# Gate logits as split products by token, and another order of splits and turns in the norm stages

### What does this kernel compute?

```python
def _rmsnorm(x, g):
    xf = x.astype(jnp.float32)
    y = xf * lax.rsqrt(jnp.mean(xf * xf, axis=-1, keepdims=True) + EPS)
    return (y * g.astype(jnp.float32)).astype(x.dtype)

def _mixer_odd(h, w_in, b_f, w_out):            # forgetting attention
    z = h @ w_in
    ...
    zf = z[..., 3 * hd:]                        # 16 gate logits per token
    return _fox_attention(q, k, v, zf, b_f) @ w_out

def _fox_attention(q, k, v, zf, b_f):
    logf = jax.nn.log_sigmoid(zf.astype(jnp.float32) + b_f.astype(jnp.float32))
    c = jnp.cumsum(logf.transpose(0, 2, 1), axis=-1)
    ...

# mLSTM mixer
    gates = proj[..., 2 * A_QK + 2 * A_V:].astype(jnp.float32) + b_gate.astype(jnp.float32)
    i_log = gates[..., :A_HEADS]
    f_log = jax.nn.log_sigmoid(gates[..., A_HEADS:])
```

### What does the change do?

The gate logits are now made like the other token products: ScalarE and VectorE split the 16 gate columns into `zw_hi` and `zw_lo` at the head of the norm stage, and TensorE forms, for each of two token tiles and eight blocks of 128 rows, three products with 128x128 token blocks as the standing weights and 16 moving columns. The padding to 32 columns, the selection matrix, and the regrouping products (`z_by_token`) with their copy are gone. In the norm stage ahead of the forgetting-attention, mLSTM and relative-position projections, VectorE's `lo_upto(p + 1)` moves from between the first two turns to between the second tile's `post` and `pre`. In the program's first norm stage, ScalarE does both first turns ahead of `hi_upto(p + 1)`.

```diff
-GATES = {FOX: 0, MLSTM: 3}
+GATES = {FOX: 0, MLSTM: 2}
-        zw = sb("zw", [P, KB, 32])
-        by_32 = sb("by_32", [P, 32])
-        z_rows = junk[:, 0:S]
+        zw = sb("zw", [P, KB, 16])
+        zw_hi = sb("zw_hi", [P, KB, 16], F32R)
+        zw_lo = sb("zw_lo", [P, KB, 16], F32R)
...
-            const(nc.gpsimd.memset(zw[:, :, 16:32], 0.0))
...
                     if ahead.get("loads") == MLSTM:
-                        pool.wait_ge(gates_made, GATES[FOX] + 1)
+                        pool.wait_ge(zw_split, 2)
...
@@ scalar engine, norms(s)
+                if s.get("loads") in (FOX, MLSTM):
+                    act.wait_ge(zw_landed, 32 * (1 + (s["loads"] == MLSTM)))
+                    nc.scalar.copy(zw_hi[:, :, :], zw[:, :, :]).then_inc(zw_split, 1)
...
                     else:
-                        turn(s, 0)
+                        turn(s, 0, 1)
                         hi_upto(p + 1)
-                        turn(s, 1)
@@ scalar engine, proj(s)
                 elif form == "gates":
                     act.wait_ge(gates_made, GATES[m] + 1)
-                    linked()
-                    nc.scalar.copy(z_rows, ps[:, b0, 0:S]).then_inc(z_rows_made, 1)
-                    act.wait_ge(gates_made, GATES[m] + 2)
-                    done = nc.scalar.copy(z[:, :, :], ps[:, b0 + 1, 0:32].rearrange("p (t c) -> p t c", t=T))
+                    done = nc.scalar.copy(z[:, :, :], ps[:, b0:b0 + 2, 0:16])
                 elif form == "sums":
-                    act.wait_ge(gates_made, GATES[m] + 3)
+                    act.wait_ge(gates_made, GATES[m] + 2)
@@ vector engine, norms(s)
+                if s.get("loads") in (FOX, MLSTM):
+                    dve.wait_ge(zw_split, 2 * (s["loads"] == MLSTM) + 1)
+                    nc.vector.tensor_tensor(zw_lo[:, :, :], zw[:, :, :], zw_hi[:, :, :].bitcast(F32),
+                                            ALU.subtract).then_inc(zw_split, 1)
...
                 else:
-                    post_tile(post, 0)
-                    pre_tile(s, 0)
-                    turn(s, 0)
-                    lo_upto(p + 1)
-                    turn(s, 1)
-                    post_tile(post, 1)
-                    pre_tile(s, 1)
-                    turn(s, 2, 3)
-                    lo_upto(p + RING - 1)
+                    for t in range(T):
+                        post_tile(post, t)
+                        if t == 1:
+                            lo_upto(p + 1)
+                        pre_tile(s, t)
+                        turn(s, 2 * t, 2 * t + 1)
                     again = steps[steps.index(s) + 5]
...
-                nc.vector.reduce_sum(by_32[:, :], ident[:, :].rearrange("p (g c) -> p c g", g=4), AX_X)\
-                    .then_inc(by_32_made, 1)
@@ tensor engine
-            def z_by_token(m, b0):
-
-                pe.wait_ge(by_32_made, 1)
-                pe.wait_ge(z_rows_made, 1 + (m == MLSTM))
-                for t in range(T):
-                    ins = nc.tensor.matmul(ps[:, b0 + 1, 16 * t:16 * t + 16], z_rows[:, t * P:(t + 1) * P],
-                                           by_32[:, 0:16], start=True, stop=True)
-                ins.then_inc(gates_made, 1)
...
                 if form == "gates":
-                    pe.wait_ge(consts_made, N_CONST)
-                    pe.wait_ge(zw_landed, 32 * (1 + (m == MLSTM)))
-                    for n, (first, xs) in enumerate(itertools.product((0, 4), (xt_hi, xt_lo))):
-                        for g in range(4):
-                            ins = nc.tensor.matmul(ps[32 * g:32 * g + 32, b0, 0:S], zw[:, first + g, :],
-                                                   xs[:, first + g, :].bitcast(F32), start=n == 0, stop=n == 3)
+                    pe.wait_ge(zw_split, 2 * (1 + (m == MLSTM)))
+                    for t in range(T):
+                        for kb in range(KB):
+                            ins = three(ps[:, b0 + t, 0:16], *x_blocks(kb, t), zw_hi[:, kb, :], zw_lo[:, kb, :],
+                                        kb == 0, kb == KB - 1)
                     ins.then_inc(gates_made, 1)
...
-                                if kb == 1 and steps[steps.index(s) - 1]["form"] == "gates":
-                                    z_by_token(m, 4 - b0)
```

More of the change, by code:

```diff
@@ L21 @@
-import itertools
 from contextlib import ExitStack
@@ L64 @@
 O_BLOCK = {SWA: 4, FOX: 0, REL: 0}
-GATES = {FOX: 0, MLSTM: 3}
+GATES = {FOX: 0, MLSTM: 2}
 LF_STEPS = 4
 MAX_REL_1 = 256
-N_CONST = 29
+N_CONST = 28
 N_ONES = 5
@@ L315, in program @@
         aug_made = sem("aug_made")
-        z_rows_made = sem("z_rows_made")
-        by_32_made = sem("by_32_made")
+        zw_split = sem("zw_split")
         lf_step = sem("lf_step")
@@ L512, in gate_columns @@
             def gate_columns(m):
-                pool.dma_start(zw[:, :, 0:16], rows(IN_W[m], 0, KB, IN_COL[m, "z"], 16)).then_inc(zw_landed, 16)
+                pool.dma_start(zw[:, :, :], rows(IN_W[m], 0, KB, IN_COL[m, "z"], 16)).then_inc(zw_landed, 16)
                 bias = A["fox_b_f"][0] if m == FOX else A["a_b_gate_2"][0]
@@ L816, in proj @@
                     act.wait_ge(gates_made, GATES[m] + 1)
-                    linked()
-                    nc.scalar.copy(z_rows, ps[:, b0, 0:S]).then_inc(z_rows_made, 1)
+                    done = nc.scalar.copy(z[:, :, :], ps[:, b0:b0 + 2, 0:16])
+                elif form == "sums":
                     act.wait_ge(gates_made, GATES[m] + 2)
-                    done = nc.scalar.copy(z[:, :, :], ps[:, b0 + 1, 0:32].rearrange("p (t c) -> p t c", t=T))
-                elif form == "sums":
-                    act.wait_ge(gates_made, GATES[m] + 3)
                     done = nc.scalar.copy(c_rows[:, :], ps[:, b0, 0:S])
```

### What does the profiler show before the change?

How to read it: one execution, slowest core, us unless ns; L and a number is a source line. 1 busy time by engine, 2 the same in 40 slices (tenths; PEclk the granted TensorE clock), 3 DMA queues, 4 the chain that set the end, 5 groups by cost and what they waited for, 6 DMA issues and landing times.

```text
span 1688.6 us, 24045 instructions
## 1 busy us (share of the span) xinstructions
PE 1585.2 (94%) x9356; PEld 1371.9 (81%) x9356; DVE 1050.3 (62%) x1242; ACT 822.9 (49%) x985; POOL 40.4 (2%) x63
## 2 busy tenths in 40 slices
PE   7999895899999999999999998978999989899998
PEld 6888794688888888779788887867888879688887
DVE  6566778666667566654566665655566664565665
ACT  5444544555445444544654444543544444654443
POOL 6000000000000000000000000000000000000000
PEclk9999996999999999999999998999999999999999
DMA  8565551265656565455265554535555555155652
GB/s 269 175 207 178 171 152 61 79 221 174 199 174 198 176 200 176 171 175 175 75 198 191 175 198 138 192 108 161 188 180 193 187 172 190 51 173 177 200 175 97
DMA packets 197254, 284.86 MB, mean 169 GB/s; under 512 B 8817, under 2 KB 149137, under 8 KB 197185
## 3 DMA queue, kind: packets, MB, share of 16 engines
q1 hardware_dynamic: 193488, 271.09, 49.0%
q0 software_dynamic: 3552, 12.28, 2.2%
q10 hardware_dynamic: 144, 0.52, 0.1%
HBM read 282.81 MB, written 1.05 MB: 168 GB/s over the span
## 4 chain that ended last, share of the span: by engine, by line
PE 83%; DVE 9%; ACT 5%; issue 2%; DMA 1%; DVEq 0%; POOL 0%; ACTq 0%; POOLq 0%
PE ps L1508 39%; PE ps L1594 21%; PE ps L1597 11%; PE ps L1498 5%; PE ps L1552 3%; DVE mx L1184 2%; DVE w_lo L994 2%; ACT shared L855 1%; PE ps L1528 1%; ACT w_hi L625 1%; PE ps L1809 1%; DVE xn L1016 1%; DVE xt L1053 1%; ACT junk L660 1%; DMA gain<-in_norm_g_dram 1%
## 5 line engine op out<-in xcount | busy, mean ns | idle before, releaser
L994 DVE TENSOR_TENSOR w_lo<-raw,w_hi 128x2048 fp32r<-128x2048 f32 x257 | 587.8, 2292 | 374.3 <-ACT w_hi L625 374.3
L625 ACT CAST w_hi<-raw 128x2048 fp32r<-128x2048 f32 x257 | 488.5, 1905 | 114.3 <-PE ps L1508 52.4
L1594 PE MATMUL ps<-xt,w_hi 128*128 128x512 f32 x1536 | 418.2, 394 | 0.0
L1594 PEld LDWEIGHTS ps<-xt,w_hi 128*128 128x128 f32 x1536 | 265.9, 189 | 38.2
L1597 PEld LDWEIGHTS ps<-xt,w_lo 128*128 128x128 f32 x1536 | 235.5, 189 | 32.4
L1597 PE MATMUL ps<-xt,w_lo 128*128 128x256 f32 x1536 | 244.1, 281 | 0.0
L1508 PE MATMUL ps<-xt,w_hi 128*128 128x256 f32 x1600 | 227.6, 285 | 3.7 <-DVE w_lo L994 3.3
L1508 PEld LDWEIGHTS ps<-xt,w_hi 128*128 128x128 f32 x1600 | 207.8, 192 | 7.6 <-DVE w_lo L994 6.0
L1508 PE MATMUL ps<-w_hi,ht_hi 128*128 128x512 f32 x528 | 163.9, 391 | 0.0
L1508 PE MATMUL ps<-w_lo,ht_hi 128*128 128x512 f32 x528 | 163.2, 390 | 0.0
L1508 PE MATMUL ps<-w_hi,ht_lo 128*128 128x512 f32 x528 | 163.2, 390 | 0.0
(11 more groups left out here) (208 smaller groups left out, 1375.8 us busy)
## 6 DMA issues: line engine op xcount, KB each, us to landing
raw<-in_ffn_w_gate_dram SPq DMA_DIRECT2D x132, 512.0 KB, 4.0
raw<-in_ffn_w_up_dram SPq DMA_DIRECT2D x132, 512.0 KB, 5.0
raw<-in_ffn_w_down_dram SPq DMA_DIRECT2D x132, 512.0 KB, 4.2
raw<-in_fox_w_in_dram SPq DMA_DIRECT2D x24, 512.0 KB, 4.6
raw<-in_a_w_in_dram SPq DMA_DIRECT2D x24, 512.0 KB, 4.5
raw<-in_w_kv_dram SPq DMA_DIRECT2D x16, 512.0 KB, 4.8
raw<-in_ab_w_in_dram SPq DMA_DIRECT2D x14, 512.0 KB, 4.8
gain<-in_norm_g_dram POOLq DMA_DIRECT2D x12, 512.0 KB, 4.1
```

The lines of the kernel that those rows point to most:

```text
L625: nc.scalar.copy(w_hi[slot][:, :], raw[slot][:, :]).then_inc(hi_made, 1)
L994: nc.vector.tensor_tensor(w_lo[slot][:, :], raw[slot][:, :], w_hi[slot][:, :].bitcast(F32), ALU.subtract).then_inc(lo_made, 1)
L1594: nc.tensor.matmul(ps[:, GU_LOOP + b, :], w_hi[slot][:, col[b]], xt[:, kb, :], start=kb == 0, stop=False)
```

### How long did it take before?

| what | value |
|---|---|
| median of three runs | 1692.83 us (1690.3 to 1693.21) |
| the profiled execution's own time | 1690.3 us |
| its span | 1688.6 us |
| mean granted TensorE clock | 0.974 of full speed |
| TensorE matmul busy | 1585.2 us (94%) |
| VectorE busy | 1050.3 us (62%) |
| ScalarE busy | 822.9 us (49%) |
| chain that ended last | PE 83%, DVE 9%, ACT 5% |
| gate products, two mixers (L1699) | 64 records, from 733.76 and from 1057.92 us |
| the two regrouping products of a mixer (L1672) | 4 records, 0.51 us |
| granted clock, 714.0 to 733.6 us | 0.79 |

### What was predicted before the run?

TensorE was taken to set the pace, with short waits for VectorE and ScalarE, so added time stays. Gates +3.6, norm stages +1.9 and start +2.2 us sum to +7.7 us: 1700.5 us, range 1695 to 1705.

### Did it help?

New time over old: 1.0093, so slower.

The changed kernel takes 1707.33 us (median; 1705.95 to 1709.83), beside 1691.95 us for the kernel before. The ratio is 1.0093, with a 95% interval from 1.0076 to 1.011: 15.4 us slower, where 7.7 were forecast, and outside the range of 1695 to 1705.

A forecast was written before the change was run, and what follows sets the result against it.

The forecast's parts named there:

- A narrow product costs its weight load: Gate products: with 16 columns the weight load remains, so 0.095 us each, beside 0.103 us for 128-column products.
- The way to no slowdown: Gates and norms: 16-column products near 0.05 us, later slack absorbs norm shifts, 1694 us; chances: same 0.08, faster 0.04.
- The term of the gates: Gate logits of two mixers: 2.8 us before, 4.6 us after, +1.8 us for each mixer, +3.6 us in all.
- The clock behind the gates: Gate products and the products behind them: the prediction named no clock fall and added no time for one.
- The start: First norm stage: cast and split of the second weight piece end at 20.7 instead of 18.5, +2.2 us.
- The norm stages: Ahead of three projections: later split delays transposes, +0.8 us for forgetting attention and mLSTM, +0.3 us relative-position; +1.9 us.

### Why was the prediction wrong in size?

**The main cause.** The 48 gate products of 16 columns in each of two mixers cost most of the loss: with them alone changed, the kernel takes 11.6 us more (ratio 1.0079, from 1.0058 to 1.01). About half of it is the products' own time, the other half the clock of TensorE, which falls to 1.2 GHz during them and stays low for 6.8 us, into the next projection. When the same products stream 128 columns instead of 16, the clock stays at 2.4 GHz there and the loss is 3.9 us (ratio 1.0028, from 1.0018 to 1.0038). By the mean clocks of all executions (an estimate: span times one minus the mean clock), the 16-column form loses 6.3 us more to the clock than the kernel before and the 128-column form 2.4 us less, and the rest of the time is 6.5 us longer in both.

**A narrow product costs its weight load: right, 0.016 us low.** The prediction said that a product of 16 columns still pays for its weight load, and put it at 0.095 us. It takes 0.111 us, and 0.111 us with 128 columns too, so up to there the count of loads, not of columns, is the price. The way to no slowdown that the prediction named, near 0.05 us for a product, falls with it. The Trainium skill, "TensorE: Matmul & The Clock Gate", section "LDWEIGHTS (loading the stationary operand)", gives the time of a load as its columns divided by 1.2, in ns; for 128 columns that is an estimate of 107 ns. The trace's 111 ns for a product agrees with it.

**The term of the gates: mis-sized twice.** The forecast was 2.8 us replaced by 4.6, +1.8 us for a mixer. The old part was nearer 2.5 us: 1.95 us from 733.68 (an estimate of when the last wide product's turn was over) to 735.63, and 0.5 us for the regrouping. The 0.35 us of idle that the forecast added is that of the weight loads; the matmuls had no hole there (14.00 us busy of the 14.00 from 733.3). The new part is 48 x 0.111 = 5.3 us. That makes +2.8 us for a mixer, and with 128 columns in each product the casts of weight pieces come 3.1 and 2.7 us later across the two groups.

**The clock behind the gates: missing, and the largest part of the miss.** The sum kept the gate products and every product behind them at full clock, and so put this term at nothing. With the gate products alone changed, the casts of the weight pieces come 6.0 and 5.9 us later across the two mixers' gates. That is some 3 us for each mixer above the products' own time. In the changed kernel TensorE was busy without a hole up to the fall (4.30 of 4.30 us), so the busy share did not foretell the fall; only the change of the columns removed it. Behind the old form, which streamed 256 columns in each product, the granted clock was 1.00 for the 14 us from 733.3.

**The start: the delay right, what it set off missing.** The forecast was +2.2 us, for the cast and split that come after one more turn. That is near what the new order costs when GpSimd's selects are cut down (1.9 us, in the trace and in the medians). With the selects it is 6.7 us in the trace (the second group of pieces is used at 34.5 instead of 27.9 us; 0.5 us of it arose ahead of the stage), and 4.1 us in the total with this order alone, with an interval from 1.9 to 5.1 us that doesn't rule out 2.2. The later split falls into the time of the selects and takes 3.97 us instead of 2.29; VectorE's norm products behind it come late as well; TensorE waits 2.5 us and then 1.2 us, and the clock falls to half at 25.4 us for 3.4 us. The step of the start that failed is that the split was moved in time at its old duration, with no look at what else ran then. The Trainium skill, "SBUF — State Buffer", section "SBUF: two separate sides", says that a VectorE operation with two SBUF inputs and a GpSimd operation that reads SBUF take turns on one pair of ports, and that the later one waits for the whole instruction. The split reads two SBUF tiles, and the trace agrees: 3.97 us beside the selects, 2.29 us without them, and beside them it ends 2.15 us behind the end of the select that had started first.

**The norm stages: one delay seen, another overlooked.** The forecast was that the transposes come 0.8 us later ahead of forgetting attention and of the mLSTM mixer, and 0.3 us ahead of the relative-position mixer. With the order of the norm stages alone changed they come 0.6 us later ahead of forgetting attention, 0.6 us later ahead of the mLSTM mixer (counted from the end of its post-norm) and 0.1 us later in the relative-position stage. What the forecast left out is the third split of that stage: its own call was dropped, so it moved behind four norm products of VectorE, and TensorE waits 1.76 us for it at the next projection, where it did not wait before. The median of the kernel with this order alone is 2.1 us longer, with an interval from 0.7 us shorter to 4.9 us longer, so that the forecast's +1.9 us agrees in part by luck: at the same mean clock of 0.974 the kernel is some 4 us longer (few executions). In the profiled execution a low stretch of the clock ahead of the gate products is missing, so that eight products take 2.11 us instead of 3.23; mean clocks above those of the kernel before occur in 4 of the 10 executions. Why the clock does not fall in these stays open.

**The sum.** The three parts alone give 11.6 + 4.1 + 2.1 = 17.8 us, beside 15.4 us for all together; the intervals cover the difference. The prediction had 3.6 + 2.2 + 1.9 = 7.7 us. Most of what it lacked is in the gates: two low stretches of the clock (6 us) and 2 us of longer products; some 2 us more are at the start.

### What carries over to other kernels?

A product with few moving columns costs its weight load: here 0.111 us for 16 columns and for 128. Where the token blocks stand and the narrow weights move, count loads; and price the clock too: here it fell during back-to-back products of 16 columns, and the wide ones behind them took 2.05 us instead of 1.20. When a change moves an instruction in time, look up what the other engines do at the new place: a VectorE operation of two SBUF inputs that slid under GpSimd's selects grew from 2.3 to 4.0 us. And compare every call that an edit moves or drops: one dropped call cost a wait of 1.76 us here.

### What was not expected of the hardware?

The granted clock fell from 2.4 to 1.2 GHz in the middle of 48 gapless narrow products (at 745.8 us, 4.3 us after the first), in both mixers and again with the gate products alone changed, and did not fall there when the same products streamed 128 columns. TensorE's time shown as busy was 100% ahead of the fall and behind it. Streaming eight times the columns cost no time by itself and gave back 7.7 us of the total.
